# Where the expert tables are converted, and in what order the key weights are folded and searched

**Trace summary.** How to read it: one execution, slowest core, us unless ns; L and a number is a source line. 1 busy time by engine, 2 the same in 40 slices (tenths; PEclk the granted TensorE clock), 3 DMA queues, 4 the chain that set the end, 5 groups by cost and what they waited for, 6 DMA issues and landing times.

```text
span 3574.4 us, 63348 instructions; the slowest of 8 cores (3538.0 to 3574.4 us)
## 1 busy us (share of the span) xinstructions
PE 2980.5 (83%) x18388; PEld 1920.8 (54%) x18388; DVE 1861.1 (52%) x6701; ACT 1144.9 (32%) x2414; POOL 374.6 (10%) x476
## 2 busy tenths in 40 slices
PE   4886587632316789999999999999999999999998
PEld 2654243212202456666666666666666666666665
DVE  5753344320045676566566666665666656643211
ACT  3652364310002333333333332332333333333211
POOL 1343144431110000000000000000000000000000
PEclk9998698866667979999999999999999999999987
DMA  8993774579995437778877877887887887887886
GB/s 255 266 239 66 145 157 118 130 144 140 136 114 144 133 105 256 248 238 260 264 247 245 269 250 231 274 253 233 268 254 233 261 258 229 246 263 234 278 271 200
DMA packets 351089, 764.32 MB, mean 214 GB/s; under 512 B 42754, under 2 KB 43924, under 8 KB 344996
## 3 DMA queue, kind: packets, MB, share of 16 engines
q1 hardware_dynamic: 342564, 693.13, 62.0%
q0 software_dynamic: 8192, 67.13, 13.6%
HBM read 792.66 MB, written 101.71 MB: 250 GB/s over the span
## 4 chain that ended last, share of the span: by engine, by line
PE 65%; SPq 6%; DVE 3%; DMA 1%; another core or an unknown queue 1%; issue 1%; DVEq 0%; ACT 0%; POOLq 0%; POOL 0%; ACTq 0%
PE ps L1417 25%; PE ps L1434 25%; PE ps L1401 13%; SPq L1281 5%; PE ps L1370 1%; DMA arena<-wqT 1%; PE ps L1360 0%; SPq L1256 0%; DVE d_tr L1669 0%; DVE d_ssb L1607 0%; DVE d_x L1766 0%; DVE d_vv L1604 0%; DVE d_idx L1611 0%; DMA d_h2r<-h2s 0%
## 5 line engine op out<-in xcount | busy, mean ns | idle before, releaser
L1434 PE MATMUL ps<-d_vg,d_ga 128*128 128x512 bf16 x4096 | 1315.8, 391 | 19.1 <-DVE d_ga L1804 9.9
L1417 PE MATMUL ps<-d_h2tt,d_utg 128*128 128x256 bf16 x8192 | 1091.2, 277 | 0.2 <-ACT d_gl L1573 0.2
L1417 PEld LDWEIGHTS ps<-d_h2tt,d_utg 128*128 128x128 bf16 x8192 | 816.3, 100 | 312.4 <-issue 30.1
L1401 PE MATMUL ps<-d_ohA,d_ohB 128*128 128x128 bf16 x2048 | 757.3, 392 | 1.1 <-DVE d_ohB L1754 0.9
L1804 DVE TENSOR_TENSOR d_ga<-d_gl,arena 128x256 bf16<-128x256 bf16 x1024 | 304.9, 298 | 864.0 <-ACT d_gl L1573 838.6
L1573 ACT ACTIVATE d_gl<-ps 128x256 bf16<-128x256 f32 x1024 | 393.4, 384 | 925.6 <-PE ps L1417 905.7
L1434 PEld LDWEIGHTS ps<-d_vg,d_ga 128*128 128x128 bf16 x4096 | 403.9, 99 | 303.8 <-issue 56.5
L1528 ACT CAST arena<-ps 128x512 bf16<-128x512 f32 x512 | 300.1, 586 | 647.2 <-PE ps L1401 639.8
L1401 PEld LDWEIGHTS ps<-d_ohA,d_ohB 128*128 128x128 bf16 x2048 | 294.5, 145 | 185.0 <-issue 13.8
L1823 POOL TENSOR_TENSOR d_x<-d_x,d_x1l 128x1024 f32<-128x1024 f32 x16 | 40.6, 2555 | 2466.9 <-DVE d_x L1766 2466.9
L1370 PE MATMUL ps<-arena,d_h2r 128*128 128x512 bf16 x512 | 124.1, 401 | 97.6 <-DMA d_h2r<-h2s 97.6
(11 more groups left out here) (234 smaller groups left out, 2772.3 us busy)
## 6 DMA issues: line engine op xcount, KB each, us to landing
d_utg<-UTs SPq DMA_DIRECT2D x512, 512.0 KB, 5.4
d_vg<-Vbs SPq DMA_DIRECT2D x512, 512.0 KB, 4.8
UTs<-put POOLq DMA_DIRECT2D x128, 256.0 KB, 21.4
Vbs<-pv POOLq DMA_DIRECT2D x128, 256.0 KB, 23.7
f_ada<-ada_wT SPq DMA_DIRECT2D x48, 512.0 KB, 9.9
f_xt<-x_pre SPq DMA_DIRECT2D x24, 1024.0 KB, 10.3
scs<-d_x SPq DMA_DIRECT2D x52, 256.0 KB, 3.2
d_ssb<-scs SPq DMA_DIRECT2D x13, 1024.0 KB, 6.8
```

The source lines that it names most:

```text
L1401: mm = e.matmul(bk(6 + gi % 2)[:, tt * 128:(tt + 1) * 128], lhsT=ob[:, :, tl], rhs=oa[:, :, tl], start=True, stop=True)
L1417: mm = e.matmul(bk(4 + k % 2)[:, 0:TT], lhsT=uv[:, k % GRP, c8, :], rhs=h2v[:, c8, :], start=(c8 == 0), stop=(c8 == 7))
L1434: mm = e.matmul(bk(part), lhsT=ga[k % NGA][:, th * 128:(th + 1) * 128], rhs=vv_[:, k % GRP, dh * 512:(dh + 1) * 512], start=(i1 == 0), sto ...
```

**Starting point.**

| | before |
|---|---|
| time, median of 3 runs (lowest, highest) | 3643.35 us (3564.58, 3782.84) |
| profiled execution, its own time | 3576.01 us |
| span of its slowest core, core 5 | 3574.4 us |
| mean granted TensorE clock, cores 0 to 3 / 4 to 7 | 0.919 / 0.909 |
| TensorE busy | 2980.5 us (83%) |
| VectorE busy | 1861.1 us (52%) |
| ScalarE busy | 1144.9 us (32%) |
| GpSimd busy | 374.6 us (10%) |
| DMA moved | 764.32 MB, 214 GB/s |

**Computes.**

```python
def modulate(h, shift, scale):
    return h * (1.0 + scale[:, None, :]) + shift[:, None, :]
...
def peer_ffn(h, w_q, sub_k1, sub_k2, expert_u, expert_v):
    ...
    qp = (ht @ w_q).reshape(T, PEER_HEADS, 2, PEER_HALF)
    s1 = jnp.einsum('thk,nk->thn', qp[:, :, 0], sub_k1)
    s2 = jnp.einsum('thk,nk->thn', qp[:, :, 1], sub_k2)
    v1, i1 = lax.top_k(s1, PEER_TOPK)
    v2, i2 = lax.top_k(s2, PEER_TOPK)
    cand_s = (v1[..., :, None] + v2[..., None, :]).reshape(T, PEER_HEADS, PEER_TOPK * PEER_TOPK)
    cand_i = (i1[..., :, None] * PEER_NKEYS + i2[..., None, :]).reshape(T, PEER_HEADS, PEER_TOPK * PEER_TOPK)
    top_s, pos = lax.top_k(cand_s, PEER_TOPK)
    idx = jnp.take_along_axis(cand_i, pos, axis=-1)
    gates = jax.nn.softmax(top_s, axis=-1)
    ...
    def expert_block(args):
        xb, eb, wb = args
        act = jax.nn.gelu(jnp.einsum('td,ted->te', xb, expert_u[eb]), approximate=False) * wb
        return jnp.einsum('te,ted->td', act, expert_v[eb])
...
    h = modulate(rmsnorm(x, norm1_g[l]), shift1, scale1)
    mix = token_mixer(h, w_in[l], gla_gate_w[l], gla_gate_b[l], gla_norm_g[l], pool_w[l], pool_scale[l], w_out[l])
    x = x + gate1[:, None, :] * mix
    h = modulate(rmsnorm(x, norm2_g[l]), shift2, scale2)
    ffn = peer_ffn(h, peer_wq[l], peer_k1[l], peer_k2[l], peer_u[l], peer_v[l])
    x = x + gate2[:, None, :] * ffn
return rmsnorm(x, final_g)
```

**Change tried.** The change places the 128 conversions anew: 24 in the prefix (two a step from step 16 on), 57 in the mixer (three a slot, from slot 0 on and at the slot's end), 47 in the expert block, where GpSimd first waits for all key weights (`s_wq`). The tiles are scored in the order 0 to 15 in place of `ORDER`. Folding and scoring of tile 0 alternate, a quarter of `Ws` (two heads) at a time, and the search of tiles 0 to 2 starts on each quarter alone. ScalarE makes all 32 fold copies, where VectorE made half, and the folds use other PSUM banks. The tiles `h2tt` are loaded as they lie in HBM and read with a stride by TensorE, and the first two are loaded later in the sync queue. Scores of tiles 9 and 10 alone are interleaved with the first gates, and those of 11 to 15 follow. In the prefix the gate bias goes in by one product with two rows (high and low part) in place of two products with one row.

```diff
-CV0 = 8
-CV1 = NS - CV0
-CV2 = CV1 + 2 * (NT + 11)
+CV0, CV0B = 8, 16
+CV1 = CV0B - CV0 + 2 * (NS - CV0B)
+CV2 = CV1 + 3 * (NT + 3)
...
-            gbr = ta("gbr", 256, parts=1)
-            gb2 = ta("gb2", 512, BF16, parts=1)
-            onesb = ta("onesb", 128, BF16, parts=1)
+            gbr = ta("gbr", 256, parts=2)
+            gbh = ta("gbh", 256, BF16, parts=2)
+            gbl = ta("gbl", 256, BF16, parts=2)
+            gb2 = ta("gb2", 256, BF16, parts=2)
+            onesb = ta("onesb", 128, BF16, parts=2)
...
-                        e.matmul(bk(1)[:, half], lhsT=onesb[:], rhs=gb2[:, 0:256], start=True, stop=False)
-                        e.matmul(bk(1)[:, half], lhsT=onesb[:], rhs=gb2[:, 256:512], start=False, stop=False)
+                        e.matmul(bk(1)[:, half], lhsT=onesb[:], rhs=gb2[:], start=True, stop=False)
...
-                        if s >= CV0:
+                        if s >= CV0B:
+                            convert(e, range(CV0B - CV0 + 2 * (s - CV0B), CV0B - CV0 + 2 * (s - CV0B) + 2))
+                        elif s >= CV0:
                             convert(e, [s - CV0])
...
                     for n in SLOTS:
-                        convert(e, range(CV1 + 2 * (n + 8), CV1 + 2 * (n + 9)))
...
+                        if n >= 0:
+                            convert(e, range(CV1 + 3 * n, CV1 + 3 * (n + 1)))
...
-            ORDER = [0, 1, 3, 4, 5, 2] + list(range(6, NT))
-            KEPT = (0, 1, 2)
-            WRITTEN = [n for n in ORDER if n not in KEPT]
+            KEPT = 3
...
                         if T >= 2:
                             e.wait_ge(p_U, NE * (T - 1))
-                        hv = h2tt[T % 2][:].rearrange("p (c t) -> p c t", c=8)
                         for sub in range(2):
-                            e.dma_start(out=hv[:, :, sub * 128:(sub + 1) * 128], in_=h2s[T * 2 + sub].rearrange("p (c t) -> p c t", c=8)).then_inc(s_h2[T % 2], 16)
+                            e.dma_start(out=h2tt[T % 2][:, sub * 1024:(sub + 1) * 1024], in_=h2s[T * 2 + sub]).then_inc(s_h2[T % 2], 16)
...
                     e.dma_start(out=kT[:], in_=kTd).then_inc(s_k, 16)
-                    e.dma_start(out=fgr[:], in_=fg_rep).then_inc(s_k, 16)
                     for i in range(8):
                         if i >= NSTG // 2:
                             e.wait_ge(p_fold, 4 * (i - NSTG // 2 + 1))
                         e.dma_start(out=wqp[i % (NSTG // 2)], in_=wqT[2 * i:2 * i + 2].rearrange("j p d -> p j d")).then_inc(s_wq[i % (NSTG // 2)], 16)
-                    for q in range(3):
-                        load_h2r(q)
-                    load_h2(0)
+                        if i < 3:
+                            load_h2r(i)
+                    e.dma_start(out=fgr[:], in_=fg_rep).then_inc(s_k, 16)
+                    for n in range(NT):
+                        if n + 3 < NT:
+                            load_h2r(n + 3)
+                        if n >= KEPT:
+                            for b4 in range(4):
+                                e.wait_ge(a_sc, 4 * n + b4 + 1)
+                                e.dma_start(out=scs[n][:, b4 * 512:(b4 + 1) * 512], in_=x2[b4 // 2][:, (b4 % 2) * 512:(b4 % 2) * 512 + 512]).then_inc(s_scw[b4], 16)
+                        if n == 10:
+                            load_scores(3)
+                            load_h2(0)
                     load_h2(1)
-                    for q, n in enumerate(ORDER):
-                        if n not in KEPT:
-                            for b4 in range(4):
-                                e.wait_ge(a_sc, 4 * q + b4 + 1)
-                                e.dma_start(out=scs[n][:, b4 * 512:(b4 + 1) * 512], in_=x2[b4 // 2][:, (b4 % 2) * 512:(b4 % 2) * 512 + 512]).then_inc(s_scw[b4], 16)
-                        if q + 3 < NT:
-                            load_h2r(q + 3)
-                        if q == 10:
-                            load_scores(3)
                     load_u(0)
...
                             if g >= 4:
-                                if half == 0:
-                                    e.wait_ge(a_fold, j - 1)
-                                else:
-                                    e.wait_ge(v_fold, j - 1)
+                                e.wait_ge(a_fold, g - 3)
                             for c4 in range(4):
                                 c = half * 4 + c4
-                                mm = e.matmul(bk(g % 4)[:, c4 * 128:(c4 + 1) * 128], lhsT=wqs[j % NSTG][:, c * 128:(c + 1) * 128], rhs=kT[:, (j % 2) * 128:(j % 2 + 1) * 128], start=True, stop=True)
+                                mm = e.matmul(bk(4 + g % 4)[:, c4 * 128:(c4 + 1) * 128], lhsT=wqs[j % NSTG][:, c * 128:(c + 1) * 128], rhs=kT[:, (j % 2) * 128:(j % 2 + 1) * 128], start=True, stop=True)
                             mm.then_inc(p_fold, 1)
...
                         if q:
                             e.wait_ge(a_sc, 4 * (q - 1) + b4 + 1)
+                        else:
+                            e.wait_ge(a_fold, 8 * (b4 + 1))
...
-                        h2v = h2tt[T % 2][:].rearrange("p (c t) -> p c t", c=8)
+                        h2v = h2tt[T % 2][:].rearrange("p (s c t) -> p c s t", s=2, c=8)
                         for c8 in range(8):
-                            mm = e.matmul(bk(4 + k % 2)[:, 0:TT], lhsT=uv[:, k % GRP, c8, :], rhs=h2v[:, c8, :], start=(c8 == 0), stop=(c8 == 7))
+                            mm = e.matmul(bk(4 + k % 2)[:, 0:TT].rearrange("p (s t) -> p s t", s=2), lhsT=uv[:, k % GRP, c8, :], rhs=h2v[:, c8, :], start=(c8 == 0), stop=(c8 == 7))
...
-                    e.wait_ge(s_k, 32)
-                    for j in range(16):
-                        fold(j)
-                    e.wait_ge(a_fold, 16)
-                    e.wait_ge(v_fold, 16)
-                    for q in range(6):
+                    e.wait_ge(s_k, 16)
+                    for b4 in range(4):
+                        for j in range(4 * b4, 4 * b4 + 4):
+                            fold(j)
+                        scores(0, b4)
+                    for q in range(1, 4):
                         for b4 in range(4):
                             scores(q, b4)
                     turn(0)
-                    for q in range(6, 10):
+                    for q in range(4, 9):
                         for b4 in range(4):
                             scores(q, b4)
                     turn(1)
-                    for b4 in range(4):
-                        scores(10, b4)
                     for gi in range(32):
                         for tt in range(4):
                             gates(0, gi, tt)
-                        if gi % 2 == 0 or gi >= 24:
-                            s = gi // 2 if gi < 24 else gi - 12
-                            scores(11 + s // 4, s % 4)
+                        if gi % 4 == 0:
+                            scores(9 + gi // 16, gi // 4 % 4)
+                    for q in range(11, NT):
+                        for b4 in range(4):
+                            scores(q, b4)
                     turn(2)
...
-                    for j in range(16):
-                        e.wait_ge(p_fold, 2 * j + 1)
-                        e.copy(out=Ws[:, 0:4, j * 128:(j + 1) * 128], in_=bk((2 * j) % 4).rearrange("p (c n) -> p c n", c=4)).then_inc(a_fold, 1)
-                    for q in range(5):
-                        copy_scores(q)
+                    for g in range(32):
+                        e.wait_ge(p_fold, g + 1)
+                        j, half = g // 2, g % 2
+                        e.copy(out=Ws[:, 4 * half:4 * half + 4, j * 128:(j + 1) * 128], in_=bk(4 + g % 4).rearrange("p (c n) -> p c n", c=4)).then_inc(a_fold, 1)
+                        if g % 8 == 7:
+                            copy_scores(0, g // 8)
+                    for b4 in range(4):
+                        copy_scores(1, b4)
                     soft(0)
-                    copy_scores(5)
+                    for n in range(2, 4):
+                        for b4 in range(4):
+                            copy_scores(n, b4)
                     turned(0)
-                    for q in range(6, 9):
-                        copy_scores(q)
+                    for n in range(4, 7):
+                        for b4 in range(4):
+                            copy_scores(n, b4)
                     soft(1)
-                    copy_scores(9)
+                    for n in range(7, 9):
+                        for b4 in range(4):
+                            copy_scores(n, b4)
                     turned(1)
-                    copy_scores(10)
                     for gi in range(32):
                         copy_gates(0, gi)
-                        s = gi // 2 if gi < 24 else gi - 12
-                        if (gi % 2 == 0 or gi >= 24) and s % 4 == 3:
-                            copy_scores(11 + s // 4)
+                        if gi % 4 == 0:
+                            copy_scores(9 + gi // 16, gi // 4 % 4)
```

(66 more changed lines are left out.)

**Estimate beforehand.** The prediction took DMA engines filled by conversions and the sync queue to bound the opening before the first products. 220 us saved without contention, less 70 charged, gave 155: 3,574 - 155 = about 3,420; predicted 3,425 us, range 3,350 to 3,510.

**After the run.** Run time went down by 3.0%.

| | before | after |
|---|---|---|
| time, median (lowest, highest) | 3606.4 us of 4 runs (3564.58, 3782.84) | 3460.78 us of 4 runs (3457.44, 3462.23) |
| span of the slowest core in the profile | 3574.4 us (core 5) | 3460.5 us (core 2) |
| first key-weight load issued, median of 8 cores | 785 us | 788 us |
| last conversion issued, median | 1056 us | 1028 us |
| first product, median | 1302 us | 1205 us |

The ratio is 0.9701, 95% interval 0.9677 to 0.9724, or 107 us of some 3,567. The medians of cores are read from each core's trace.

What follows compares the result with a forecast made beforehand.

Steps and rivals of the forecast that it cites:

- the first product at 1145 us: Opening of the expert block: products start at 1145 us, from 1075 without contention plus 70 us charged; 155 us saved.
- the stretch from there to the end at 2,275 us: From first product to end: 2,275 us of TensorE-bound products, which stays as it is.
- Key weights nearly alone on the DMA engines: Start of expert block: only up to eight leftover conversions share the engines; fold ends about 850 us, tile 1 starts near 890.
- Without contention the products would start at 1075 us: Expert block's opening: tile 1 near 890 instead of 1111.7, then products at 1075 without contention, 220 us saved.
- The charge for score stores and h2 loads beside the conversions: Expert block's opening: 47 conversions, about 250 us of full DMA, delay softmax and turn of tiles 1 and 2; 70 us.
- The load of the h2 tiles in 256-byte runs holds the sync queue: Expert block before: one issue takes 83.5 us; next score tile (89 us) and first softmax wait, VectorE idle 80.7 us.
- Three conversions a slot fit in the mixer: Mixer: three conversions take 16 us of DMA in slots of about 19 us, about 5.5 us of full DMA each.
- slow down the key weights by 20 to 40 us: Start of expert block: up to eight conversions left over from the mixer share the DMA engines, 20 to 40 us.
- The products untouched, the strided right side free: Expert products: 2,275 us of TensorE-bound work stays as it is, and the strided rhs should cost nothing.

**Why the prediction was right, and which term was mis-sized.**

The forecast was 3,425 us (3,350 to 3,510), about 155 us saved, faster. Measured were 3,461 us and 107 us. The change acts, as forecast, between the end of the mixer and the first product. How near the number came is in part luck. The forecast had the first product at 1145 us; on the slowest core it came at 1213, 68 us late. It put the stretch from there to the end at 2,275 us, which is that of core 5 of the kernel before; that core ran its last 150 us at a granted clock of 0.81. On the slowest core after it took 2,247 us, and those 28 us hid part of the miss.

The main cause of the outcome: until the first product, the kernel is bound by its own conversions of the expert tables (DMAs that GpSimd issues). They fill the DMA engines, and the sync queue, with key weights, score tiles and score stores, gets only every second packet beside them: with the 47 conversions of the expert block left out of the kernel after, the first product came 154 us earlier. The first product follows the last conversion by a stretch of routing and gate work. Before, the last conversion was issued at 1056 us and the first product came 246 us later; after, 1028 and 177. Of the 97 us gained there, 32 are the wait for the key weights together with the h2 load as it lies: put into the kernel before they bring the first product from 1302 to 1270 us, and each alone leaves it at 1301. The other 65 come with the rest of the change. 58 of them are the earlier end of the conversions (1086 to 1028 us), which is what eleven conversions fewer in the expert block cost at 5.3 us each (34 were issued in 180 us); that this is their cause is read from the traces, and the new places of the conversions were not run alone. The last 7 us, the distance from the last conversion falling from 185 to 177 us, are left for the new order of tiles, searches and copies and for the later h2 load, which were not run alone either. These parts don't simply add: between the two kernels without GpSimd's wait (before with the h2 load as it lies, and after) the same rest of the change took the distance from 238 to 215 us.

Point by point:

- Key weights nearly alone on the DMA engines, and the fold (the product of query weights and keys, which every score needs) ending at about 850 us: right, it was 842. Taking GpSimd's wait away from the kernel after brought the late weights back (216.5 us of waits) and cost 23 us.
- Without contention the products would start at 1075 us: 24 us too late. With the 47 conversions of the expert block left out they started at 1051. This error hid part of the next one.
- The charge for score stores and h2 loads beside the conversions, 70 us: this is the term that was mis-sized. It measured 154 us (1205 - 1051, and 3,461 - 3,307 in time). The mechanism was the one named, for tile 1: its softmax stood behind the stores in program order, and VectorE waited 141 us for it. The 70 us were given without a sum, beside the megabyte of each tile. The runs show what it should have been made of: the engines alternate by packets, 2,188 of 2 KB and less beside 2,191 of 8.2 KB on average in 180 us, so that a tile of scores takes some 50 us, and tiles 4, 5 and 6 had to pass before the softmax of tile 1.
- The load of the h2 tiles in 256-byte runs holds the sync queue, with it the next score tile and so the first softmax: right as a reading (its four issues took 197 us, two of them 84 and 86), but taking it away alone in the kernel before gained nothing at the first product (1301 us). The next holder, the score stores, ended at the same moment, when the conversions did.
- Three conversions a slot fit in the mixer, at 5.5 us of full DMA each: true inside the slots, where TensorE's last product came at 743 us on the slowest core after, against 761 on that before. The price was too high there: between 400 and 700 us a pair took 2.9 us of all 16 engines before (32.1% for 33 pairs) and 4.2 us after (59.1% for 42). It failed at the end. Nine conversions were issued in the last slots, eight pairs were still under way, and the expert block opened at 788 us instead of 785. The forecast had them slow down the key weights by 20 to 40 us; the weights landed in 8 to 10 us each (medians of the cores). By the traces the block had waited for the conversions first: all engines stood idle while the DMA engines worked until about 787 us. Without those nine, and without their work, the block opened 46 us earlier and the kernel took 3,419 us, 41 less.
- The products untouched, the strided right side free: right, 2,226 to 2,229 us after against 2,228 to 2,232 on six cores before. Only the 2,275 us that the forecast put for this stretch were those of a core with a slow end.

**What to carry to other kernels.**

When a background stream of large-packet DMAs shares the engines with small-packet transfers, price the small ones by packets and not by bytes: here one packet of the sync queue passed each engine every 1.31 us on average, with packets of 256 bytes to 4 KB before and of 2 KB after. So make the runs on the critical queue long, issue nothing unneeded ahead of them, and count the background work that must end first. Removing one of several waits that end at the same moment gains nothing, and two parts that each left the first product at 1301 us brought it to 1270 together. By the traces, background DMAs issued at the end of a stage can hold the stage open, so put the last of them where the engines still have work.

**What the runs showed of the hardware.**

- Two DMA queues in use at once moved packets in equal numbers: 2,191 and 2,188 in 180 us after, 3,169 and 3,170 in 260 us before, while their engine time stood at 91.1% to 8.1% and 84.7% to 14.4%. A packet is one contiguous run: 16 KB of a conversion (2.36 us, median, in the kernel after), 2 KB of a score store (0.10 us). Each transfer also has 16 packets of 4 bytes, and these take turns like the others.
- A pair of HBM-to-HBM conversions (float32 to bf16, 2 x 256 KB written) passed every 5.3 us with the engines full beside the sync queue's packets (34 in 180 us after, 49 in 260 before), and took 4.8 us of all 16 engines after. It isn't a constant: in the mixer of the kernel before a pair took 2.9 us.
- The issue of a DMA itself can block: four issues of the 256-byte form held the sync queue 196.7 us, the same tiles as they lie 49.7 us, both beside running conversions. It depends on what stands ahead: with GpSimd's wait put into the kernel before, the four 256-byte issues took 10.1 us, and the next two issues behind them 77.4 us.
- In steady products on all eight cores the granted clock was 0.99 to 1.00 from 1400 to 2900 us. In the kernel before it was 0.81 on cores 4 and 5 alone for the last 150 us, with cores 6 and 7 of the same die at 1.00, and 0.81 on cores 6 and 7 alone from 100 to 150 us, with cores 4 and 5 at 1.00. The Trainium skill, TensorE: Matmul & The Clock Gate, Part 1, states a current limiter at 13/16 of the clock for a whole die once three of its cores run dense matmuls; the level agrees (13/16 is 0.81), the whole die and the steady products here don't, and for this kernel the measurement decides.
